# Weight loads of a two-layer hybrid step: one transfer per step, or one per weight half

## The diff under test

Each step's load becomes two transfers, one per half, with a semaphore for each slot and half. A half is issued when the same half of step n-2 is split, and ScalarE waits for its own half. In down steps, whose halves are 11 tiles of rows in place of 16, the second half of a slot now begins at the slot's middle.

```diff
--- before.py
+++ after.py
@@ -352,7 +352,7 @@
         sel2_ready = sem("sel2_ready")
         zr_landed, zr_hi_done, zr_split, zr_done, zr_drained = (sem(name) for name in zr_hist)
 
-        weights_landed = [sem("weights_landed0"), sem("weights_landed1")]
+        weights_landed = [sem(f"weights_landed{i}") for i in range(4)]
         ada_landed = [sem("ada_landed0"), sem("ada_landed1")]
         cond_w_landed = [sem(f"cond_w_landed{s}") for s in range(4)]
         y_stored, x_scaled = sem("y_stored"), sem("x_scaled")
@@ -508,11 +508,14 @@
         def _(sp):
             def load_step(seg, n, par, ls):
 
-                if not (isinstance(n, int) and n < 2):
-                    sp.wait_ge(split_done, n * 2 - 2)
                 rows = src[seg.kind][bass.ds(ls + (seg.first + seg.layer * LAYER_STEPS.get(seg.kind, 0)), 1)]
-                sp.dma_start(raw[:, par, 0:seg.width], rows.rearrange("a p n -> p (a n)")) \
-                    .then_inc(weights_landed[par], 16)
+                rows = rows.rearrange("a p n -> p (a n)")
+                w = seg.width // 2
+                for h in range(2):
+                    if not (isinstance(n, int) and n < 2):
+                        sp.wait_ge(split_done, n * 2 + (h - 3))
+                    sp.dma_start(raw[:, par, h * KT * P:h * KT * P + w], rows[:, h * w:(h + 1) * w]) \
+                        .then_inc(weights_landed[2 * par + h], 16)
 
             def load_pair(p):
 
@@ -1225,15 +1228,15 @@
 
             def split(seg, n, par, h):
 
-                act.wait_ge(weights_landed[par], (n - par) * 8 + 16)
+                act.wait_ge(weights_landed[2 * par + h], (n - par) * 8 + 16)
                 if not (isinstance(n, int) and n == 0):
                     act.wait_ge(half_done, n * 2 + (h - 1))
                 w = seg.width // 2
-                act.activation(w_hi[:, h, 0:w], raw[:, par, h * w:(h + 1) * w], ACT.Copy).then_inc(hi_done, 1)
+                act.activation(w_hi[:, h, 0:w], raw[:, par, h * KT * P:h * KT * P + w], ACT.Copy).then_inc(hi_done, 1)
 
             def high_part(seg, n, par, h, k0, k1):
 
-                act.wait_ge(weights_landed[par], (n - par) * 8 + 16)
+                act.wait_ge(weights_landed[2 * par + h], (n - par) * 8 + 16)
                 at0 = h * KT * P
                 return act.activation(w_hi[:, h, k0 * P:k1 * P], raw[:, par, at0 + k0 * P:at0 + k1 * P], ACT.Copy)
 
@@ -1613,7 +1616,7 @@
 
                 dve.wait_ge(hi_done, n * 2 + (h + 1))
                 w = seg.width // 2
-                dve.tensor_tensor(w_lo[:, h, 0:w], raw[:, par, h * w:(h + 1) * w], w_hi[:, h, 0:w].bitcast(F32),
+                dve.tensor_tensor(w_lo[:, h, 0:w], raw[:, par, h * KT * P:h * KT * P + w], w_hi[:, h, 0:w].bitcast(F32),
                                   ALU.subtract).then_inc(split_done, 1)
 
             def low_part(seg, n, par, h, k0, k1):
```

## What the kernel has to compute

```python
for layer in range(DEPTH):
    mp = adaln(c_prompt, w_ada[layer], b_ada[layer])
    hp = modulate(yp, g_mix[layer], mp[0], mp[1])
    ...
    # layer 0: mix_ab(hp @ w_in_ab, ...); layer 1: mix_cd(hp @ w_in_cd, ...)
    yp = yp + mp[2][:, None, :] * (op @ w_out[layer])
    yp = swiglu_sublayer(yp, mp[3], mp[4], mp[5], g_ffn[layer], w_ffn_gate[layer],
                         w_ffn_up[layer], w_ffn_down[layer])
    ...
```

## Baseline

| | before |
|---|---|
| median of 3 runs | 2845.38 us (2844.91 to 2850.88) |
| the profiled execution's own time | 2843.5 us |
| its span | 2841.7 us |
| PE busy (matmul) | 2727.0 us, 96% |
| DVE busy | 1409.2 us, 50% |
| ACT busy | 1147.5 us, 40% |
| main DMA queue, share of 16 engines | 57.6% |
| mean over the span | 212 GB/s |

### One profiled run, no edit

The page is one execution under the profiler, slowest core; times in us unless marked ns, Lnnn a source line. Parts: engine busy times, 40 slices in busy tenths (PEclk is TensorE's granted clock), DMA queues, the critical chain, the costliest instruction groups (busy, mean ns, idle before and its releaser), DMA issues.

```text
span 2841.7 us, 47805 instructions
## 1 busy us (share of the span) xinstructions
PE 2727.0 (96%) x20179; PEld 2511.8 (88%) x20179; DVE 1409.2 (50%) x1897; ACT 1147.5 (40%) x1449; POOL 78.4 (3%) x104
## 2 busy tenths in 40 slices
PE   5899998999999999999999999998999999999998
PEld 1688975888988888898899889898999999999998
DVE  1599846445444333443444546645544444454444
ACT  2333254235334322333443535524444433444433
POOL 1000010010000000000000000001000000000000
PEclk7899996999999999999999999889999999999999
DMA  9667775676777788777734353424444344444443
GB/s 394 270 255 281 274 235 90 262 274 242 275 292 273 275 314 317 301 276 292 267 139 165 140 174 140 145 89 150 148 151 174 145 166 177 162 170 155 150 163 135
DMA packets 75910, 603.57 MB, mean 212 GB/s; under 512 B 21037, under 2 KB 22509, under 8 KB 24186
## 3 DMA queue, kind: packets, MB, share of 16 engines
q1 hardware_dynamic: 75770, 601.54, 57.6%
HBM read 592.02 MB, written 9.49 MB: 212 GB/s over the span
## 4 chain that ended last, share of the span: by engine, by line
PE 89%; DMA 5%; DVE 4%; ACT 1%; issue 1%; SPq 0%; POOL 0%; DVEq 0%; ACTq 0%
PE ps L723 26%; PE ps L725 25%; PE ps L724 25%; PE ps L930 5%; DMA pre_ring<-in_w_ada 3%; DMA aring<-in_w_ada 2%; DVE cacc L1726 1%; PE ps L943 1%; DVE w_lo L1616 0%; PE ps L915 0%; DVE tn L1829 0%; DMA raw<-in_w_cd 0%; DVE act_lo L1851 0%; DVE aring L1992 0%; PE ps L901 0%
## 5 line engine op out<-in xcount | busy, mean ns | idle before, releaser
L1616 DVE TENSOR_TENSOR w_lo<-raw,w_hi 128x2048 fp32r<-128x2048 f32 (+1 forms) x396 | 822.3, 2077 | 1095.9 <-ACT w_hi L1232 1095.8
L723 PE MATMUL ps<-act_hi,w_hi 128*128 128x288 f32 x4224 | 1263.7, 299 | 16.2 <-DVE w_lo L1616 7.6
L724 PE MATMUL ps<-act_hi,w_lo 128*128 128x288 f32 x4224 | 1249.6, 296 | 0.0
L725 PE MATMUL ps<-act_lo,w_hi 128*128 128x288 f32 x4224 | 1245.3, 295 | 0.0
L1232 ACT ACTIVATE w_hi<-raw 128x2048 fp32r<-128x2048 f32 (+1 forms) x396 | 688.2, 1738 | 1077.4 <-PE ps L725 1054.1
L723 PEld LDWEIGHTS ps<-act_hi,w_hi 128*128 128x128 f32 x4224 | 794.5, 188 | 71.5 <-issue 65.3
L725 PEld LDWEIGHTS ps<-act_lo,w_hi 128*128 128x128 f32 x4224 | 798.0, 189 | 0.0
L724 PEld LDWEIGHTS ps<-act_hi,w_lo 128*128 128x128 f32 x4224 | 795.8, 188 | 0.1
L723 PE MATMUL ps<-hid_hi,w_hi 128*128 128x288 f32 x1408 | 418.9, 298 | 0.0
L724 PE MATMUL ps<-hid_hi,w_lo 128*128 128x288 f32 x1408 | 415.8, 295 | 0.0
L725 PE MATMUL ps<-hid_lo,w_hi 128*128 128x288 f32 x1408 | 414.3, 294 | 0.0
(11 more groups left out here) (306 smaller groups left out, 1565.4 us busy)
## 6 DMA issues: line engine op xcount, KB each, us to landing
aring<-in_w_ada SPq DMA_DIRECT2D x176, 1024.0 KB, 8.1
raw<-in_w_gu SPq DMA_DIRECT2D x88, 2048.0 KB, 8.1
raw<-in_w_dn SPq DMA_DIRECT2D x64, 1408.0 KB, 6.0
raw<-in_w_ab SPq DMA_DIRECT2D x20, 2048.0 KB, 8.3
raw<-in_w_out SPq DMA_DIRECT2D x16, 2048.0 KB, 8.2
raw<-in_w_cd SPq DMA_DIRECT2D x13, 2048.0 KB, 8.2
pre_ring<-in_w_ada SPq DMA_DIRECT2D x16, 1024.0 KB, 10.2
aring<-in_state_glaT SPq DMA_DIRECT2D x4, 1024.0 KB, 7.3
```

The costliest lines, as they stand in the source:

```text
L723: pe.matmul(bank, w_hi[:, h, cols], hi[:, kt, :], start=begin, stop=False)
L724: pe.matmul(bank, w_lo[:, h, cols], hi[:, kt, :], start=False, stop=False)
L725: mm = pe.matmul(bank, w_hi[:, h, cols], lo[:, kt, :], start=False, stop=end)
L1616: dve.tensor_tensor(w_lo[:, h, 0:w], raw[:, par, h * w:(h + 1) * w], w_hi[:, h, 0:w].bitcast(F32), ALU.subtract).then_inc(split_done, 1)
```

## Forecast, written ahead of the run

Where the change acts, the prediction took TensorE to bound the kernel. Its sum was 2845.4 us less 3.4 us at the second query step, with nothing for the additions: about 2842 us, between 2838 and 2848 us.

## On the chip

Change in run time: -0.21%.

The changed kernel took 2837.74 us (median of 8 runs, 2835.12 to 2840.02) beside 2845.31 us (8 runs, 2841.91 to 2850.88) of the kernel before. The ratio on record is 0.9979, with a 95% interval of 0.9969 to 0.9988: faster by 6.0 us, between 3.4 and 8.8 us. The two medians alone would make it 0.9973, or 7.6 us, which lies within that interval. The profiled executions took 2838.4 us after and 2843.5 us before, with spans of 2836.6 and 2841.7 us, so the two traces differ by 5.1 us. A change in the code moves the lines: L723, L930, L514 and L1232 of before are L726, L933, L517 and L1235 after.

The account below looks back on a forecast made before the run.

Parts of the forecast that it names:

- the second query step: Where the weight load stands behind two cache loads: a first half landing about 3.4 us before the whole saves that time.
- The bound on that term: At the second query step: TensorE can gain at most the 4.2 us that it idled at once for split weights.
- the one place where the change acts: Over the whole kernel: only the second query step gains, 3.4 us in all.
- the steady steps: Weights lie there before ScalarE is free, so neither earlier issue nor separate landing shortens anything: no gain.
- The additions: One more issue per step and half the bytes per row in each transfer, beside the path: no cost.
- The rival: Doubled transfers cost 1.4 us each, making loads late: 0.2 us in each of 80 steps, 2858 us; slower by over 0.2%: 0.07.

## Looking back

### Why the prediction was nearly right, and what it missed

The forecast was 2842 us from 2845.4 us, a gain of 3.4 us, with a range from 2838 to 2848 us. The ratio makes the gain 6.0 us (3.4 to 8.8 us): on the time forecast from, 2839.4 us. The median of the changed kernel's own runs, 2837.74 us, is just below the range. The forecast gave a change within 0.2% a chance of 0.76 and a gain of more than that 0.17; 0.9979 lies just beyond that bound, and its interval reaches to both sides of it.

**The main cause: the second query step of layer 1, as predicted.** The load of its weights stands behind two cache loads on the queue, and ScalarE waited 12.0 us for it while TensorE ran dry for 4.36 us (1.43 us after). With a semaphore per half ScalarE starts when the first half is there. With this part of the change alone (both halves issued as late as before) the kernel took 0.9981 of the time before (0.9972 to 0.9990); with the two transfers alone, issued and awaited together, 1.0000 (0.9991 to 1.0009). In the traces the stretch around that step fell from 54.4 to 50.9 us in both kernels that have the separate landing, the larger part of the 5.1 us between the traces before and after. With the one load simply moved ahead of the caches, and no halves at all, it fell to 48.5 us and the kernel took 0.9982 (0.9972 to 0.9992): the load is late, and the split only shortens its last part.

**The size of that term came out right by luck, from two errors.** The forecast put 3.4 us on it, because a half was to land so much ahead of the whole, at 3.3 us for each 1000 KB. That rate came from two median times to landing over the whole kernel. On this busy queue the second half landed 2.5 us after the first (ScalarE starts on them at 1649.07 and 1651.55 us), which is 1024 KB at 423 GB/s. The Trainium skill, page "DMA: Bandwidth & Descriptors", section on the anatomy of one DMA, puts a fixed 2.0 us on each transfer and its bytes at 436 GB/s, for transfers issued by GpSimd; by that 1024 KB more are an estimated 2.4 us. The 2.5 us here, for transfers issued by SyncE, agree with it. What came with the landing is 2.2 us: TensorE starts the step 40.2 us into the stretch in place of 42.4 us. With two transfers per step but one wait for both it was 41.8 us (both issued late) and 42.0 us (the first issued early), so the separate landing itself is worth 1.6 to 1.8 us, and the rest isn't explained. Another 1.3 us came from the step's start on (10.6 us in place of 12.0 us to the end of the stretch), where TensorE of the kernel before ran for 3.41 us at its lower clock (granted 0.50). The forecast had no term for that, and it isn't shown that the change causes it: with the early issue but one wait for the whole step the clock stayed up as well.

**The bound on that term was read from another wait.** The forecast said that TensorE could gain no more than the 4.2 us that it idled at once for split weights. That wait ends at 137.87 us, in the opening, and is 4.20 us after the change too. The idle time at the query step was 4.36 us, listed under a copy by ScalarE, so that the number was nearly right by chance. Nor does it bound what the late load cost: with the load moved ahead of the caches the stretch gained 5.9 us, idle time and clock together.

**The step that failed: that the second query step is the one place where the change acts.** Of the steady steps the forecast said that "neither the earlier issue of the first half nor the separate landing shortens anything". It asked only whether ScalarE gets its weights in time, and there it was right: the two long steady stretches took 467.6 and 692.2 us in both kernels. But the queue carries something else, the modulation weights of layer 0, and for them TensorE did wait, 2.3 us in five places in the trace of before, all in the down steps, whose 10.85 us are the shortest steps with such loads. The earlier issue moves half of a step's weights from shortly ahead of a pair of modulation loads to right behind the pair before it, so less stands ahead of the modulation weights. They land 6.9 us after their issue in place of 8.1 us, the waits fall to 0.3 us, and the last down steps with such loads take 90.4 us in place of 92.8 us. With the early issue undone the modulation weights landed in 7.9 us, the waits were 2.1 us and that stretch 92.8 us. With the early issue kept and the separate landing undone it was 7.0 us, 1.1 us and 91.2 us, and the kernel took 0.9991 of the time before (0.9980 to 1.0001). This is the 2.4 us that the sum lacked. It rests on one trace of each kernel: the times agree with it but don't show it by themselves, as that interval reaches 1. The 2.3 us stood on the page of before, as idle time ahead of the modulation matmuls (L930), and not under the tile that the change loads.

**The additions cost nothing, as predicted.** Twice the number of transfers, issued and awaited together, gave 1.0000 (0.9991 to 1.0009). The rival, that their fixed part would make modulation loads late, didn't come: the waits for them fell with the change, and with the two transfers alone they stayed at 2.2 us.

### What to carry to other kernels

When a transfer is issued earlier or cut in two, look for who gains in everything that shares its queue, not only for its own consumer: here 2.4 us went to weights that the diff doesn't name. A load that is waited for once in the whole kernel is first a question of its place in the order of issue; moving it ahead (0.9982 of the time before) was worth about as much as halving all 201 loads (0.9979). The time that a further transfer takes on a busy queue (2.5 us here) is not the one that medians over the kernel give (3.4 us), so take it from two landings in a row. And before a wait in a list is used as a bound, look up when it happened.

### What the runs showed of the hardware

The share of packet time on the main queue rose from 57.6% to 60.6% with the same 601.5 MB, but not through the number of transfers: it was 57.1% and 57.3% in the two kernels that issued both halves together, and 60.6% in both that issued them apart. Over the steps of layer 1 between 2050 and 2800 us it was 44.8% before, 44.2% with the halves issued together and 49.7% after. So it is two transfers apart that take more packet time than one of double size, or than two in a row; why, no run here shows.

Six profiles of nearly the same kernel differ by up to 5.5 us in the opening and first mixer alone (501.4 to 506.9 us), while the steady steps agree within 0.02 us. A gain of 2 us could be seen in a stretch of the trace, but not in single runs, which scatter by 5 to 16 us (2835.12 to 2840.02 us with the change, 2836.95 to 2852.90 us over 35 runs of the kernel before).
